# The transition matrix of a state-space mixer handed to TensorE in two parts, with value products between them

**Trace summary.** The page is one execution under the profiler, slowest core; times in us unless marked ns, Lnnn a source line. Parts: engine busy times, 40 slices in busy tenths (PEclk is TensorE's granted clock), DMA queues, the critical chain, the costliest instruction groups (busy, mean ns, idle before and its releaser), DMA issues.

```text
span 371.4 us, 5079 instructions; the slowest of 8 cores (365.2 to 371.4 us)
## 1 busy us (share of the span) xinstructions
PE 346.1 (93%) x1890; PEld 299.5 (81%) x1890; DVE 261.4 (70%) x371; ACT 196.6 (53%) x321; POOL 104.2 (28%) x122
## 2 busy tenths in 40 slices
PE   6799995999979999999999999788999999999993
PEld 6678895999969988778999988665688888888882
DVE  3599998299998348754511164887999877777773
ACT  4689582212025645463311154768896666666642
POOL 5799999950248311251300010000000000000000
PEclk9999997999998699999999999999988888888999
DMA  5988300003411310582000199469999999998001
GB/s 87 274 291 286 115 2 0 2 2 133 154 61 52 117 55 3 179 293 98 1 2 0 30 301 362 157 217 291 317 349 334 326 308 337 333 342 299 3 0 57
DMA packets 19133, 60.98 MB, mean 164 GB/s; under 512 B 2328, under 2 KB 4632, under 8 KB 19108
## 3 DMA queue, kind: packets, MB, share of 16 engines
q1 hardware_dynamic: 19108, 60.66, 50.3%
HBM read 60.10 MB, written 0.55 MB: 163 GB/s over the span
## 4 chain that ended last, share of the span: by engine, by line
PE 64%; DVE 18%; DMA 8%; issue 4%; ACT 3%; SPq 2%; DVEq 0%; ACTq 0%
PE ps L1509 18%; PE ps L1510 17%; PE ps L1511 17%; DMA fb<-cum_scratch 4%; DMA xt<-x_t 4%; PE ps L1537 3%; DVE tm L895 2%; DVE mb L895 2%; PE ps L1747 1%; DVE hs L895 1%; DVE zz L1047 1%; DVE slot_lo L895 1%; DVE mt L895 1%; PE ps L1625 1%; PE ps L1760 1%
## 5 line engine op out<-in xcount | busy, mean ns | idle before, releaser
L1371 POOL TENSOR_TENSOR k_lo<-kf,k_hi 128x512 fp32r<-128x512 f32 (+2 forms) x11 | 16.8, 1530 | 90.8 <-ACT k_hi L624 90.8
L1509 PE MATMUL ps<-slot_hi,op_hi 128*128 128x384 f32 (+1 forms) x120 | 41.7, 348 | 0.0
L1510 PE MATMUL ps<-slot_lo,op_hi 128*128 128x384 f32 (+1 forms) x120 | 40.7, 339 | 0.0
L1511 PE MATMUL ps<-slot_hi,op_lo 128*128 128x384 f32 (+1 forms) x120 | 40.6, 338 | 0.0
L1509 PE MATMUL ps<-op_hi,kw_hi 128*128 128x512 f32 (+2 forms) x96 | 37.0, 386 | 2.8 <-DVE kf L895 2.8
L1510 PE MATMUL ps<-op_lo,kw_hi 128*128 128x512 f32 (+2 forms) x96 | 35.8, 372 | 0.0
L1511 PE MATMUL ps<-op_hi,kw_lo 128*128 128x512 f32 (+2 forms) x96 | 35.6, 371 | 0.0
L996 DVE SCALAR_TENSOR_TENSOR vs<-ps,rn,vs 128x384 fp32r<-128x384 f32 x14 | 8.6, 616 | 24.3 <-ACT vs L600 24.0
L895 DVE TENSOR_TENSOR split_a<-panel_raw,split_a 128x1024 fp32r<-128x1024 f32 x21 | 24.9, 1218 | 1.0 <-ACT split_a L724 1.0
L624 ACT ACTIVATE k_hi<-kf 128x512 fp32r<-128x512 f32 (+2 forms) x12 | 6.8, 562 | 35.0 <-DVE kf L895 35.0
L895 DVE TENSOR_TENSOR pt<-ps,pt 128x512 fp32r<-128x512 f32 (+1 forms) x24 | 14.3, 621 | 13.6 <-ACT pt L685 13.4
(11 more groups left out here) (345 smaller groups left out, 971.2 us busy)
## 6 DMA issues: line engine op xcount, KB each, us to landing
panel_raw<-w_panels SPq DMA_DIRECT2D x30, 512.0 KB, 9.5
more<-w_panels SPq DMA_DIRECT2D x14, 512.0 KB, 11.7
raw_d<-w_panels SPq DMA_DIRECT2D x14, 512.0 KB, 10.8
raw_m<-w_panels SPq DMA_DIRECT2D x7, 512.0 KB, 10.3
xt<-x_t SPq DMA_DIRECT2D x6, 512.0 KB, 14.4
kw_raw<-w_k SPq DMA_DIRECT2D x6, 512.0 KB, 3.4
fb<-cum_scratch SPq DMA_DIRECT2D x6, 512.0 KB, 6.7
raw_h<-w_panels SPq DMA_DIRECT2D x5, 512.0 KB, 12.1
```

The source lines that it names most:

```text
L1371: return pool.tensor_tensor(out, a, b, op)
L1509: pe.matmul(out, w_hi, x_hi, start=first, stop=False)
L1510: pe.matmul(out, w_hi, x_lo, start=False, stop=False)
L1511: return pe.matmul(out, w_lo, x_hi, start=False, stop=last)
```

**Timings so far.**

| what | value |
|---|---|
| time, median of 3 runs | 373.69 us (371.79 to 374.32) |
| the profiled execution's own time | 373.19 us |
| span of the slowest core in it | 371.4 us (cores 365.2 to 371.4) |
| TensorE (PE) busy | 346.1 us, 93% |
| VectorE (DVE) busy | 261.4 us, 70% |
| ScalarE (ACT) busy | 196.6 us, 53% |
| GpSimd (POOL) busy | 104.2 us, 28% |

**Reference program.**

```python
def s5_mixer(u, log_dt, a_re, a_im, b_re, b_im, c_re, c_im, d_skip, w_glu, b_glu):
    ...
    bbar_re = coef_re[..., None] * br - coef_im[..., None] * bi
    bbar_im = coef_re[..., None] * bi + coef_im[..., None] * br
    ug = u.reshape(bsz, seq, SSM_GROUPS, SSM_GROUP)
    x_re = jnp.einsum('bsgc,gpc->sbgp', ug, bbar_re.astype(dtype))
    x_im = jnp.einsum('bsgc,gpc->sbgp', ug, bbar_im.astype(dtype))
    ...
    _, _, h_re, h_im = lax.associative_scan(_complex_affine_combine, elems, axis=0)
    y = (jnp.einsum('sbgp,gcp->bsgc', h_re, c_re)
         - jnp.einsum('sbgp,gcp->bsgc', h_im, c_im))
    ...

def reference(x, ...):
    h = rms_norm(x, g_pre_mix[l])
    proj = h @ w_in[l]
    u_ssm, qkv_dsa, qkv_fox, f_logit = jnp.split(proj, offsets, axis=-1)
    y_ssm = s5_mixer(u_ssm, ...)
    y_dsa = dilated_attention(qkv_dsa[:, :, 0] * scale, qkv_dsa[:, :, 1], qkv_dsa[:, :, 2])
    ...
```

**Change tried.** The complex product that makes `mt` now hands over its real half first (`mt_re`), then VectorE makes the low part of a value tile and of the queries, and then the imaginary half (`mt_im`). TensorE turns the own positions first, then the real half, runs half of value tile 2, then turns the pairs (`two`, now copied by ScalarE) and the imaginary half, and runs the other half of tile 2. Half of value tile 4 moves ahead of the own positions' products. GpSimd makes the near table in one piece instead of three, once `mt_im` is there, with its scratch in `more`. VectorE moves the product `key_evac(1, 0)` ahead of the last sum of `hs`. Lines that only drop the old scratch tiles are left out.

```diff
@@ -103,10 +103,10 @@
 
 
 
-S5_PE = before(ug_mm=1, ut_mm=4, bbt_mm=1, mb_mm=4, uot_mm=1, uo_mm=1, xp_mm=1, xo_mm=1, y5_mm=1, gt_mm=1, glu_mm=1)
-S5_ACT = before(ug_done=1, ut_done=1, bbt_done=1, mb_done=1, uot_done=1, uo_done=1, gelu_done=1, gt_done=1, glu_sig=1)
-S5_DVE = before(ud_done=2, mt_done=1, xp_used=1, start_done=1, xo_used=1, h_done=1, y5_sum=1, glu_sum=1, y5_gated=1, y5_scaled=1)
-S5_POOL = before(bb_set=1, e8_done=1, e1_near=1, e1_done=1)
+S5_PE = before(ug_mm=1, ut_mm=4, uot_mm=1, mb_re=2, bbt_mm=1, mb_im=2, uo_mm=1, xp_mm=1, xo_mm=1, y5_mm=1, gt_mm=1, glu_mm=1)
+S5_ACT = before(ug_done=1, ut_done=1, uot_done=1, two_done=1, bbt_done=1, mb_done=1, uo_done=1, gelu_done=1, gt_done=1, glu_sig=1)
+S5_DVE = before(ud_done=2, mt_re=1, mt_im=1, xp_used=1, start_done=1, xo_used=1, h_done=1, y5_sum=1, glu_sum=1, y5_gated=1, y5_scaled=1)
+S5_POOL = before(bb_set=1, e8_done=1, e1_done=1)
 
 
 NORMS = before(ssm=1, dsa=1, fox=1, z=2, x2=2, o=2)
@@ -200,7 +200,7 @@
         rC = region("attention_region", 2 * SLOT + 32 * KB,
                     [("vs", [P, NT, NH, 2 * DH], f32r)],
                     [("qw_hi", [P, KT, ATT_W], f32r), ("qw_raw", [P, KT, ATT_W], f32)],
-                    [("decay8", [P, NJ, NC], f32)], [("decay2", [P, NJ, P], f32), ("turn_tmp", [P, ATT_W], f32)],
+                    [("decay8", [P, NJ, NC], f32)], [("decay2", [P, NJ, P], f32)],
                     [("skip", 12 * KB, None), ("qw_lo", [P, KT, ATT_W], f32r)],
                     [("skip", 2 * SLOT, None), ("xt", [P, KT, SEQ], f32)],
                     [("skip", 2 * SLOT, None), ("ud", [P, 2, SEQ], f32), ("ug", [P, G, TS, CH], f32),
@@ -234,8 +234,7 @@
                      ("kr", [P, TURNS, NJ], f32), ("wp", [P, 2, TURNS, NJ], f32), ("bbar", [P, 2, NJ, CH], f32),
                      ("scr", [P, 2, 4, NJ], f32)],
                     [("wg", [P, 2, SSM_W], f32), ("row", [P, 2, SSM_W], f32)], [("raw_h", [P, D], f32)])
-        rI = region("gate_region", 2 * KB, [("bbt", [P, 2, 2, P], f32)], [("kf", [P, HALF], f32)],
-                    [("far_tmp", [P, 2, NJ, NC - ST], f32)])
+        rI = region("gate_region", 2 * KB, [("bbt", [P, 2, 2, P], f32)], [("kf", [P, HALF], f32)])
         op_hi, op_lo = rA["op_hi"], rA["op_lo"]
         slot_hi, slot_raw, slot_lo, kw_hi, kw_raw, kw_lo, uh, ul, u_raw, panel_raw, mx_hi, mx_lo, h2_hi, h2_lo = (
             rB[n] for n in ("slot_hi", "slot_raw", "slot_lo", "kw_hi", "kw_raw", "kw_lo", "uh", "ul", "u_raw",
@@ -254,7 +253,7 @@
         bc, uot = (rG[n] for n in ("bc", "uot"))
         sp, pwb, ang, kr, wp, bbar, scr, wg, row = (
             rH[n] for n in ("sp", "pwb", "ang", "kr", "wp", "bbar", "scr", "wg", "row"))
-        bbt, kf, far_tmp = rI["bbt"], rI["kf"], rI["far_tmp"]
+        bbt, kf = rI["bbt"], rI["kf"]
         more = sb("more", [P, 3, D])
         ya = sb("ya", [P, 2 * ATT_W])
         yn = sb("yn", [P, SSM_W])
@@ -646,19 +645,25 @@
                 ins = act.activation(ut[:, 4 * a:4 * a + 4, :], quarters(a)[:, :, 0:NC], ACT.Copy)
             ins.then_inc(s5_act, 1)
             value_high(0, 1, VD_BANK[1])
-            act.wait_ge(s5_pe, S5_PE["bbt_mm"] + 1)
-            act.wait_ge(s5_pool, S5_POOL["e1_near"] + 1)
-            act.activation(bbt[:].rearrange("p r n s -> p (r n) s"), quarters(7), ACT.Copy).then_inc(s5_act, 1)
-            for a in range(4):
-                act.wait_ge(s5_pe, S5_PE["mb_mm"] + a + 1)
-                ins = act.activation(mb[:, a // 2, 4 * (a % 2):4 * (a % 2) + 4, :], quarters(a), ACT.Copy)
-            ins.then_inc(s5_act, 1)
             act.wait_ge(s5_pe, S5_PE["uot_mm"] + 1)
             act.wait_ge(s5_pool, S5_POOL["bb_set"] + 1)
             for a in range(2):
                 ins = act.activation(uot[:, :, :, a, :], ps[:, 7, a * SSM_W:(a + 1) * SSM_W].rearrange(
                     "p (j g c) -> p g j c", g=2, c=CH), ACT.Copy)
             ins.then_inc(s5_act, 1)
+
+            def transition_copies(r, made):
+                for a in range(2):
+                    act.wait_ge(s5_pe, S5_PE[made] + a + 1)
+                    ins = act.activation(mb[:, r, 4 * a:4 * a + 4, :], quarters(2 * r + a), ACT.Copy)
+                return ins
+
+            transition_copies(0, "mb_re")
+            act.wait_ge(s5_dve, S5_DVE["mt_im"] + 1)
+            act.activation(two[:], mt[:, :, :, (TS - 2) * CH:], ACT.Copy).then_inc(s5_act, 1)
+            act.wait_ge(s5_pe, S5_PE["bbt_mm"] + 1)
+            act.activation(bbt[:].rearrange("p r n s -> p (r n) s"), quarters(7), ACT.Copy).then_inc(s5_act, 1)
+            transition_copies(1, "mb_im").then_inc(s5_act, 1)
             act.wait_ge(s5_pe, S5_PE["uo_mm"] + 1)
             act.activation(uo[:].rearrange("p n g t -> p (n g) t"), quarters(7), ACT.Copy).then_inc(s5_act, 1)
             value_high(0, 2, VD_BANK[2])
@@ -1009,20 +1014,17 @@
             a_re, a_im = (pwb[:, r].rearrange("p l j -> p j l").unsqueeze(3).to_broadcast(shape) for r in range(2))
             b_re, b_im = (bbar[:, r].unsqueeze(2).to_broadcast(shape) for r in range(2))
             m_re, m_im = (mt[:, r].rearrange("p j (s c) -> p j s c", s=TS) for r in range(2))
-            u1, u2 = (mb[:, r].rearrange("p j (s c) -> p j s c", s=TS) for r in range(2))
+            u1, u2 = (more[:, r, :].rearrange("p (j s c) -> p j s c", j=NJ, s=TS) for r in range(2))
             dve.wait_ge(s5_pool, S5_POOL["bb_set"] + 1)
             tt(u1, a_re, b_re, ALU.mult)
             link(tt(u2, a_im, b_im, ALU.mult))
-            link(tt(m_re, u1, u2, ALU.subtract))
-
+            tt(m_re, u1, u2, ALU.subtract).then_inc(s5_dve, 1)
+            value_low(0, 0, VD_BANK[0])
+            query_low(0)
+            dve.wait_ge(s5_dve, S5_DVE["mt_re"] + 1)
             tt(u1, a_re, b_im, ALU.mult)
             link(tt(u2, a_im, b_re, ALU.mult))
-            link(tt(m_im, u1, u2, ALU.add))
-
-            dve.tensor_copy(two[:], mt[:, :, :, (TS - 2) * CH:]).then_inc(s5_dve, 1)
-
-            value_low(0, 0, VD_BANK[0])
-            query_low(0)
+            tt(m_im, u1, u2, ALU.add).then_inc(s5_dve, 1)
 
             def turned_back(x_re, x_im, e, n, z, between=None):
 
@@ -1095,9 +1097,9 @@
             key_evac(0, 1)
             tt(tm[:, 0], zz[:, 0], e1[:, 1], ALU.mult)
             link(tt(tm[:, 1], zz[:, 1], e1[:, 0], ALU.mult))
+            key_evac(1, 0)
             link(tt(hs[:, 1], tm[:, 0], tm[:, 1], ALU.add))
             dve.sem_inc(s5_dve, 1)
-            key_evac(1, 0)
             dve.memset(pr[:, DIL_TILE * P:DIL], 0.0)
 
             def row_max(u):
@@ -1443,34 +1445,32 @@
                 while have < n:
                     new = min(have, n - have)
                     w_re, w_im = (wp[:, r, b, :].unsqueeze(1).unsqueeze(3).to_broadcast((P, 2, NJ, new)) for r in range(2))
-                    times(e[:, :, :, have:have + new], e[:, :, :, 0:new], w_re, w_im, far_tmp[:, :, :, 0:new])
+                    part = more[:, 2, 0:2 * NJ * new].rearrange("p (r j c) -> p r j c", r=2, j=NJ)
+                    times(e[:, :, :, have:have + new], e[:, :, :, 0:new], w_re, w_im, part)
                     have, b = have + new, b + 1
 
             table(e8, 3, NC)
             pool.sem_inc(s5_pool, 1)
             near = TS // 2
             table(e1, 1, near)
-            pool.sem_inc(s5_pool, 1)
 
             def by_turn(a):
                 return a.rearrange("p j (a b) -> p j a b", b=near)
 
-            pool.wait_ge(q_mm, 1)
+            pool.wait_ge(s5_dve, S5_DVE["mt_im"] + 1)
             e1_re, e1_im = (by_turn(e1[:, r]) for r in range(2))
-            at_once = ATT_W // (NJ * near)
-            for at in range(1, P // near, at_once):
-                new = min(at_once, P // near - at)
-                shape = (P, NJ, new, near)
-                near_re, near_im = (e1[:, r, :, 0:near].unsqueeze(2).to_broadcast(shape) for r in range(2))
-                far_re, far_im = (e8[:, r, :, at:at + new].unsqueeze(3).to_broadcast(shape) for r in range(2))
-                s1, s2 = (by_turn(a[:, 0:NJ * new * near].rearrange("p (j c) -> p j c", j=NJ)) for a in (ya, turn_tmp))
-                there = slice(at, at + new)
-                tt(e1_re[:, :, there], near_re, far_re, ALU.mult)
-                tt(s1, near_im, far_im, ALU.mult)
-                tt(e1_im[:, :, there], near_re, far_im, ALU.mult)
-                link(tt(s2, near_im, far_re, ALU.mult))
-                tt(e1_re[:, :, there], e1_re[:, :, there], s1, ALU.subtract)
-                link(tt(e1_im[:, :, there], e1_im[:, :, there], s2, ALU.add))
+            new = P // near - 1
+            shape = (P, NJ, new, near)
+            near_re, near_im = (e1[:, r, :, 0:near].unsqueeze(2).to_broadcast(shape) for r in range(2))
+            far_re, far_im = (e8[:, r, :, 1:1 + new].unsqueeze(3).to_broadcast(shape) for r in range(2))
+            s1, s2 = (by_turn(more[:, r, 0:NJ * new * near].rearrange("p (j c) -> p j c", j=NJ)) for r in range(2))
+            there = slice(1, 1 + new)
```

(44 more changed lines are left out.)

**Predicted.** TensorE was taken as the limit, through its waits and low clock. Key (2,0) 5.7 us earlier, less 0.7 us, gave 5.0 us: 373.7 to 368.7 us, range 366.8 to 371.6.

**Outcome.** Faster: a run takes 1.0% less time than it did.

The kernel after takes 370.36 us, median of 8 runs (369.07 to 371.98), beside 373.34 us for the kernel before (371.79 to 374.32, 8 runs). The ratio is 0.9899, with a 95% interval from 0.9871 to 0.9927: about 3.8 us less by the ratio, 3.0 us by the medians. The ratio leaves out five of the eight runs after, in which the cores of one die ran over 1% longer than the others at a lower clock; the medians hold all runs. The forecast was 368.7 us, so the sign was right and the size too large.

What follows compares the result with a forecast made beforehand.

Steps and rivals of the forecast that it cites:

- 3.6 us from VectorE's chain: Prefix products start at about 65.3 instead of 68.94 us, so VectorE's turns and scans come 3.6 us earlier.
- 2.1 us from the key move: At TensorE's second wait, key (2,0) no longer hangs on the key product (1,0) behind VectorE's 3.29 us sum; 2.1 us.
- 0.7 us off: Taken off the gain at the end, since the states and row maxima come only 3.6 us earlier.
- The first wait: TensorE's 3.8 us wait for VectorE's transition matrix and low queries; filled with work, with 0.3 us of new waiting.
- The 2.5 us that were put down to the low clock: Behind the first wait the granted clock was 0.50 for five microseconds, said to cost TensorE about 2.5 us more.
- the way to the other side: Clock falls among transposes, one-piece GpSimd table slows VectorE's turns, late imaginary half adds a wait: 374.5 us; slower chance 0.05.
- GpSimd's low weights set the start of key (2,0): At the second wait, low weights end at 105.3 us, against a start of 111.0 before: 5.7 us earlier.
- the same fall of the clock: At the second wait TensorE still waits some 2 us for key (2,0), with the clock falling as before.
- No late wait behind it: Behind the second wait TensorE is the limit, so most of the 5.7 us reaches the end.
- A rival: From a follow-up: weights of key 2 made earlier start (2,0) 1.5 us sooner, about 368 us; no chance given.

**Why the prediction was right in its sign and too large.**

The kernel became faster by 1.0% (ratio 0.9899, 370.36 us beside 373.34 us); 368.7 us was forecast, a gain of 5.0 us where 3.0 to 3.8 us came. **The main cause of the gain is the key product (1,0) ahead of VectorE's last sum**: that two-line move alone in the kernel before gave 0.9885 (0.9842 to 0.9928), as much as the whole change. The handover in two parts, with the one-piece table, gave 0.9942 (0.9918 to 0.9965) without it and nothing measurable on top of it; on top of the handover the key move gave the step from 0.9942 to 0.9899. So the shares do not add up. The forecast had given the handover the larger part.

The starts below are means of the eight cores in one profiled execution of each kernel. The prefix turn and the own turn are VectorE's first operations on the states of the 768 earlier positions and of the own ones, key (2,0) is the first matmul of `keys(2, 0)`, the second of the two places where TensorE waits, and the output product is the first product with `hs` behind it. In the forecast's own terms the sum was 3.6 us from VectorE's chain, 2.1 us from the key move and 0.7 us off, 5.0 us. Measured were 2.0 us, 2.0 us and 0.55 us off, which is 3.45 us at the output product.

1. *The first wait, for the transition matrix, is filled and the clock stays full there, so VectorE's prefix turn starts 3.6 us earlier.* Right. The wait of 3.8 us on the slowest core is gone from every core but for 0.6 us at most, the granted clock between 60 and 65 us went from 0.50 on that core, and 0.81 on the mean, to 1.00 on every core, and the prefix turn started 4.05 us earlier. The 2.5 us that were put down to the low clock there were too much for the mean core. On core 0 of the kernel before TensorE also waited 1.1 us, after its slow transposes, for a copy that GpSimd's near table held back. Dropping that hold alone, with the order left, gave 0.9996, so it was no gain by itself either.

2. *VectorE's chain of turns and scans therefore comes 3.6 us earlier.* This step failed, and it is the term that was too large: 4.05 us at the prefix turn had become 1.93 us at the own turn (81.77 against 83.70 us) and 2.0 us at the end of GpSimd's low weights (104.80 against 106.79 us). The chain now runs beside GpSimd's table: from turn to turn it took 14.45 us before, 16.57 us after, and 13.13 us with the table's six far operations left out. Two scans of 768 columns took 3.40 us alone and 4.86 us beside the table on one core, 6.98 us on another. The forecast had named this as the way to the other side and given it no term in the sum. Whether the table in one piece costs more than in three pieces at the same place was not tried. The Trainium skill states, in SBUF — State Buffer, section "Who interferes with whom", that a VectorE instruction with two SBUF inputs contends with a GpSimd instruction that reads SBUF, and that one with at most one SBUF input doesn't, outside the two-port modes. The trace agrees with both halves: the turn's product that reads PSUM and one table kept its 1.82 us for two beside the table and without it, while the sum of two SBUF operands went from 0.96 to 2.17 us.

3. *Behind the key move GpSimd's low weights set the start of key (2,0), at 105.3 us, 5.7 us earlier than before.* The binding wait was right. The place (104.86 us on the mean, 105.84 us on the slowest core) came out close by luck. All terms had been read from core 5 of the kernel before, which ran some 2 us behind the others: its low weights ended at 108.9 us, where the mean was 106.79 us, so a shift of 2.0 us on the mean gives almost the same place as one of 3.6 us on core 5. The gain was 4.0 us on the mean (104.86 against 108.86 us), not 5.7: 2.0 us by the key move, as made alone, which the forecast had right with 2.1, and 2.0 us by the earlier low weights instead of 3.6.

4. *TensorE still waits some 2 us there with the same fall of the clock, and most of the gain reaches the end.* Right as it stands, but it hid why the handover adds nothing to the key move. In the kernel after TensorE stood 2.2 to 2.7 us at key (2,0), the clock fell to its lower level of 1.2 GHz for a part of the way, and the way to the output product took 6.89 us; in the kernel before, where two of the eight cores waited only 1.0 us and kept their clock, it had taken 6.34 us. That took 0.55 us off the gain. The forecast took off 0.7 us for another reason, that the states and row maxima come only 3.6 us earlier; no run shows that, so the likeness is luck. With the key move alone TensorE reached this wait late, stood 0.4 to 0.8 us, kept its full 2.4 GHz and needed 5.00 us. So the output product came at 111.86 us there and at 111.75 us in the kernel after: the handover brought key (2,0) 2.0 us earlier and paid 1.9 us back, because arriving earlier at a wait that others end makes the wait longer. Ten useless products of the identity put into the wait show that it is the clock: the start of key (2,0) stayed (104.99 us), the way was 5.00 us again, and the ratio fell from 0.9899 to 0.9858 (0.9831 to 0.9884), 368.83 us. The Trainium skill says in TensorE: Matmul & The Clock Gate, section "What's actually happening", that the throttled state is the default and that activity releases it; the trace agrees, as products that compute nothing held the granted clock at 1.00 up to 110 us on all eight cores.

5. *No late wait behind it.* Right: the 3.45 us at the output product and the 3.8 us at the end agree within what one profiled execution of each kernel can tell.

Of the three things that the forecast named on the way to a slower kernel, the clock did not fall among the transposes (granted clock 1.00 from 55 to 65 us on every core), the imaginary half added at most 0.6 us of waiting, and only the table beside VectorE came true.

A rival was that low weights made earlier would free the second wait. It gave 0.9918, no better than the kernel after: GpSimd's operation then ran beside VectorE's pair of products, which took 5.33 us instead of about 3.1, and TensorE stood 1.5 to 3.1 us one step sooner. How much of the kernel's time is left in the overlap was not tried in a kernel that computes the reference; without the far table the ratio was 0.9810.

**What to carry to other kernels.**

Read a gain at the next place where engines meet, not where it arises: ask who ends that wait and whether the engine that was made faster merely arrives sooner, stands longer and starts again at the low clock. Before moving large blocks of work, try the one operation in front of the releaser of the wait; here two lines did what the whole change did. Give an overlap that you name as a danger a term in the sum; here it took back 2.1 us of 4.05. And take start times from all cores: a forecast place read off one late core came true here although the shift in it was nearly twice too large.

**What the runs showed of the hardware that was not expected.**

- Work that computes nothing made the kernel faster: ten products of the identity in a wait of 2.2 to 2.7 us held the clock at full and took the ratio from 0.9899 to 0.9858. Twenty of them overran the wait by 1.8 us on core 0 and gave 0.9909.
- The length of a wait alone didn't decide on the clock. Behind the first value tiles of the kernel before, waits of 2.35 us on cores 3 and 7 left the granted clock at 1.00 up to 65 us, while waits of 3.8 to 4.5 us on the other six were followed by the lower clock. At key (2,0) waits of 2.2 to 2.7 us were followed by the lower clock on all eight cores of the kernel after.
- A float32 product of the 128x128 identity is recorded as two matmuls, 40 in 4.73 us, 0.24 us for each product, where four transposes of the same size took 0.60 us, 0.15 us each.
- One GpSimd operation of 3.37 us lengthened a pair of VectorE products from about 3.1 to 5.33 us, and the pair of large table sums took 5.3 to 6.7 us beside VectorE.
